# Reordering the head of the state-space scan in an eight-core decoder kernel

**Profile.** The page is one execution under the profiler, slowest core; times in us unless marked ns, Lnnn a source line. Parts: engine busy times, 40 slices in busy tenths (PEclk is TensorE's granted clock), DMA queues, the critical chain, the costliest instruction groups (busy, mean ns, idle before and its releaser), DMA issues.

```text
span 1175.3 us, 16139 instructions; the slowest of 8 cores (1155.8 to 1175.3 us)
## 1 busy us (share of the span) xinstructions
PE 1136.1 (97%) x6130; PEld 915.3 (78%) x6130; DVE 692.6 (59%) x1148; ACT 582.8 (50%) x1204; POOL 176.2 (15%) x176
## 2 busy tenths in 40 slices
PE   8999999999999999998998999999999999999988
PEld 8889778987789877987676788886777666669754
DVE  6587357973579745795278412144454579977623
ACT  6254675336754368443784311133344557765422
POOL 0100232002320023300243000000002124310000
PEclk9999999999999999999888888999999999999999
DMA  9113221512315113150628221253323355463210
GB/s 270 51 37 66 50 78 37 153 55 51 76 33 178 36 50 79 37 153 1 154 48 279 73 87 55 60 170 121 104 91 105 121 187 181 161 220 103 67 73 19
DMA packets 63631, 116.68 MB, mean 99 GB/s; under 512 B 25562, under 2 KB 47522, under 8 KB 59458
## 3 DMA queue, kind: packets, MB, share of 16 engines
q1 hardware_dynamic: 63554, 115.65, 32.4%
HBM read 102.27 MB, written 13.36 MB: 98 GB/s over the span
## 4 chain that ended last, share of the span: by engine, by line
PE 81%; DVE 8%; issue 4%; ACT 2%; DMA 2%; POOL 2%; SPq 0%; DVEq 0%; ACTq 0%; POOLq 0%
PE bank L567 12%; PE bank L568 11%; PE bank L569 11%; PE bank L2093 4%; PE bank L2095 4%; PE bank L2094 4%; PE bank L2116 4%; PE bank L2118 4%; PE bank L2117 4%; PE bank L2159 3%; PE bank L2169 3%; DVE xbc L1851 2%; PE bank L2155 2%; PE bank L859 2%; PE bank L971 2%
## 5 line engine op out<-in xcount | busy, mean ns | idle before, releaser
L2093 PE MATMUL bank<-uH,wxh 128*128 128x344 f32 x536 | 177.8, 332 | 10.0 <-DVE wxl L1758 7.4
L2094 PE MATMUL bank<-uL,wxh 128*128 128x344 f32 x536 | 172.5, 322 | 0.0
L2095 PE MATMUL bank<-uH,wxl 128*128 128x344 f32 x536 | 172.4, 322 | 0.0
L2093 PEld LDWEIGHTS bank<-uH,wxh 128*128 128x128 f32 x536 | 102.0, 190 | 14.4 <-issue 10.1
L2094 PEld LDWEIGHTS bank<-uL,wxh 128*128 128x128 f32 x536 | 101.9, 190 | 1.4 <-issue 1.4
L2095 PEld LDWEIGHTS bank<-uH,wxl 128*128 128x128 f32 x536 | 101.9, 190 | 0.0
L1851 DVE SCALAR_TENSOR_TENSOR xbc<-raw,cw,xbc 128x1035 f32<-128x1035 f32 x72 | 93.5, 1298 | 2.5
L558 DVE SCALAR_TENSOR_TENSOR wl<-wr,gk,wh 128x512 fp32r<-128x512 f32 x120 | 81.1, 747 | 9.2 <-ACT wh L547 8.8
L567 PE MATMUL bank<-wh,yh 128*128 128x512 f32 (+1 forms) x192 | 80.9, 421 | 1.9 <-DVE wl L555 0.8
L567 PE MATMUL bank<-wh,uqH 128*40 128x512 f32 (+1 forms) x200 | 80.5, 403 | 1.2 <-DVE uqL L515 1.2
L569 PE MATMUL bank<-wh,yl 128*128 128x512 f32 (+1 forms) x192 | 80.1, 417 | 0.0
(11 more groups left out here) (311 smaller groups left out, 2435.3 us busy)
## 6 DMA issues: line engine op xcount, KB each, us to landing
wr<-in_wblk SPq DMA_DIRECT2D x21, 2048.0 KB, 10.3
wx<-in_win SPq DMA_DIRECT2D x24, 512.0 KB, 5.6
mix<-scratch_acum SPq DMA_DIRECT2D x20, 512.0 KB, 4.5
wz<-in_wz SPq DMA_DIRECT2D x4, 2048.0 KB, 11.3
scratch_yT<-yT SPq DMA_DIRECT2D x20, 256.0 KB, 4.5
yin<-scratch_yT SPq DMA_DIRECT2D x10, 512.0 KB, 4.8
h<-in_xr SPq DMA_DIRECT2D x5, 512.0 KB, 5.8
scratch_h<-h SPq DMA_DIRECT2D x5, 512.0 KB
```

Of the source, the lines that this page charges most:

```text
L2093: pe.matmul(to, wxh[:, n % 3, k, :], high, start=(k == 0), stop=False)
L2094: pe.matmul(to, wxh[:, n % 3, k, :], low, start=False, stop=False)
L2095: last = pe.matmul(to, wxl[:, n % 3, k, :], high, start=False, stop=(k == KT - 1))
```

**Old kernel.**

| what | value |
|---|---|
| time, median of 3 runs | 1220.67 us (1168.42 to 1287.75) |
| the profiled execution's own time | 1177.1 us |
| its span, slowest core (core 3) | 1175.3 us |
| spans of the 8 cores | 1155.8 to 1175.3 us |
| mean granted TensorE clock of the cores | 0.963 to 0.989 |
| TensorE busy | 1136.1 us, 97% of the span |
| VectorE, ScalarE, GpSimd busy | 692.6, 582.8, 176.2 us |
| chain that ended last | TensorE 81%, VectorE 8%, issue 4% |

**Task.**

```python
proj = u @ in_w                                   # z (gate), xbc (x, B and C columns), dt
acc = conv_b + sum(xpad[:, k:k + L] * conv_w[k] for k in range(CONV_K))
xbc = silu(acc)
acum = cumsum(dt * A, axis=2)
decay_ls = exp(where(causal, seg, -inf))          # seg: differences of acum
cb = einsum('bclgn,bcsgn->bclsg', C, B)
y_diag = einsum('bclsgr,bcsgrp->bclgrp', cb[..., None] * decay_ls, xdt)
states = einsum('bcsgn,bcsgrp->bcgrpn', B, xdt * decay_end[..., None])
h = h * chunk_decay + states                      # scanned over the chunks
y = (y_diag + y_off + x * d_skip) * silu(z)
y = y * rsqrt(mean(y * y over a group) + EPS) * norm_w
```

**Patch.** Gate product 1 of the last group moves from the front of the first closing to the front of `("x", g)`, where the other groups have it. Twelve products of the tile of ones with itself, whose result nothing reads, are put between the last group's second opening and its first closing. In groups 1 to 3 VectorE makes the low part of column 4 ahead of the convolution of column 2, not behind it; in group 0 it makes it ahead of `softened()`. In every group ScalarE takes unit 0's x out before it takes the packed x.

```diff
+        COVER = 12
...
             if last:
-                return {0: [("z", g, 1)], 2: [("z", g, 2)], 4: [("z", g, 3)], 5: [("z", g, 4)], 6: [("z", g, 5)]}.get(u, [])
+                return {2: [("z", g, 2)], 4: [("z", g, 3)], 5: [("z", g, 4)], 6: [("z", g, 5)]}.get(u, [])
...
-            return columns + [("z", g, 0)] + ([("z", g, 1)] if g < NG - 1 else []) + [("x", g)]
+            return columns + [("z", g, 0), ("z", g, 1), ("x", g)]
...
                 for it in lead(g):
-                    evacuate(it)
+                    if it != ("x", g):
+                        evacuate(it)
...
                 take_unit(n0)
+                evacuate(("x", g))
                 decay(n0)
...
                     if n < 2:
                         low_x(n + 2)
+                    if g and f == 2:
+                        low_x(n + 2)
                     if not (g and f == 0):
                         convolve(n)
                     if n == 1:
                         steps()
                     if n == 2:
+                        low_x(n + 2)
                         softened()
-                    if (n >= 2 and g == 0 or f >= 2) and n + 2 < NG * CF:
+                    if f > 2 and n + 2 < NG * CF:
                         low_x(n + 2)
...
+            def keep_busy(count):
+
+                pe.wait_ge(q["yT_ready"], (NG - 1) * NY)
+                for x in range(count):
+                    pe.matmul(bank[:, 3, 0:P], ones[:, :], ones[:, :], start=True, stop=True)
...
                     for it in fill(g, u):
                         item(it)
+                    if u == 0 and g == NG - 1:
+                        keep_busy(COVER)
```

**Predicted.** TensorE, busy 97% of the span, was taken as the bound. 8 us at a steady clock, plus 3 us of clock on most cores and some 10 more on two, gave 1150 to 1160 us; predicted 1162, range 1142 to 1212.

**Outcome.** The edit saved 1.1% of the run time.

| | before | after |
|---|---|---|
| time, median (lowest to highest) of 4 runs each | 1196.10 us (1168.42 to 1287.75) | 1157.16 us (1154.70 to 1159.05) |
| after against before, comparable runs | | 0.9889, 95% interval 0.9849 to 0.9929 |
| the profiled execution: own time, span of the slowest core | 1177.1, 1175.3 us | 1159.05, 1157.3 us |
| spans of the 8 cores | 1155.8 to 1175.3 us | 1146.5 to 1157.3 us |
| mean granted clock of the cores | 0.963 to 0.989 | 0.983 to 0.993 |

The kernel is 1.1% faster, about 13 us.

The account below looks back on a forecast made before the run.

Parts of the forecast that it names:

- The sum at a steady clock: TensorE's savings at the fifth column, unit 0's x and the last group's head, with the clock's term left out: 8 us.
- VectorE has room and TensorE gets about 6 us back: Fifth column's low part ahead of a convolution in groups 1 to 3: of 7.4 us of TensorE waits, about 6 back.
- taking unit 0's x first shortens four waits by 1 us in all: TensorE's four waits of 2.6 us for unit 0's x get shorter by about 1 us in all.
- the head of the last group is worth only 1 us at a steady clock: Gate product fills the 3.20 us wait; first closing, needing its mix, starts near 560.1 instead of 561.27; twelve products lie in idle time.
- the 3.20 us wait lowers the clock behind it: Last group's head: clock 1.00 up to the wait, then a mean of 0.89 of 30 us on core 0, 3 us lost.
- 3 us on most cores: With no long idle at the last group's head, the clock's fall is smaller or gone: 3 us gained on most cores.
- the same wait keeps two cores at 0.81 until 730 us: Behind the last group's 3.20 us wait, cores 2 and 3, the slowest, stay near 0.81 until about 730 us.
- some 10 us more on the two that set the end: Clock gain on the two slowest cores once the long idle at the last group's head is gone: some 10 us more.
- The forecast of the time: Whole kernel: 1150 to 1160 us against the lowest time before, 1168.42; put a little higher for the median, at 1162 us.
- 0.38 was given to a gain of over 2%: Chances for the whole kernel: faster by over 2% 0.38, within 2% 0.56, slower by over 2% 0.06.
- The way to a slower kernel: Idle spot elsewhere, as before the second or third closing, holds every core at 0.81 for 180 us: about 1200 us.

**Why the prediction was right about the waits and wrong about the low clock.**

The main cause of the measured 1.1% is the low part of the fifth column's weights, made ahead of a convolution (in the first group ahead of another piece of VectorE's work). TensorE had stood four times before that column, 7.4 us in all, and all four waits went. With this part alone the kernel's steady time (span times granted clock) fell from 1145.2 to 1138.4 us; with the whole change less this part it stayed at 1144.2, where the whole had 1137.9. Filling those waits with products of the ones instead gained nothing (ratio 0.9991, 0.9976 to 1.0006), so it is the time that TensorE gets back which counts. The sum at a steady clock, 8 us, came near: 7.1 us with the whole change beside the kernel before on one chip (1145.0 to 1137.9).

- That VectorE has room and TensorE gets about 6 us back: right. It got 6.3 to 6.8. Of the 7.4 us some came back as waits for a bank (2.7 us on core 0, where 0.5 stood before), since ScalarE comes to that bank only after the column weights' DMA (3.28 us of waiting) and the gate weights' copy (3.60 us).
- That taking unit 0's x first shortens four waits by 1 us in all: about right, 0.5 to 0.7 us by the trace (each 0.52 us, after 0.77 in the middle groups). It was never run alone.
- That the head of the last group is worth only 1 us at a steady clock: right, and it was less. The reorder took away a wait of 3.20 us and brought 2.92 us of products of the ones and 1.02 us at the second closing. With only the head changed steady time was 1145.4 against 1145.2 us. The working had one thing wrong: it let the first closing begin when its mix is ready, 5.8 us after x, but the closing's first product reads only the state. Without the twelve products it ran 2.62 us after x, and the product with the mix 5.97 us after x; with them these are 5.36 and 6.32. So the twelve do not lie wholly inside what would be idle.
- That the 3.20 us wait lowers the clock behind it: right. With the wait filled by products of the ones and nothing else changed, all eight cores kept a higher clock from 540 to 580 us (mean 0.97 against 0.87) and the mean core lost 4.2 us less to it. "3 us on most cores" is the right size, but not all of it is this wait's: a core lost 3.8 us less to the clock with the whole change, only 1.2 us of these were lost again when the head's part of the change was left out, and with only the fifth column's low part made earlier a core lost 2.0 us less, though the fall at the head was still there. With only the head changed it lost 2.7 us less. The parts don't add up, and no run shows why.
- That the same wait keeps two cores at 0.81 until 730 us, and that this is where "some 10 us more on the two that set the end" come from: wrong. This is the step that failed. The trace of the kernel before already tells the two falls apart on core 3. Its clock fell at the wait to about half, was back at 1.00 for 9.5 us with TensorE busy throughout, then 0.66 for 5 us and 1.00 for 4 us, and only from 574 us on 0.81 (on core 2 the gap is less clear, 0.82 to 0.88 from 555.5 to 570 us and then 1.00 for 4 us):

```profile
552.00:555.50 3.50, 3.09 (x18) 2.26 (x17) 1.02 (x3) 2.63 (x11) 0.32 (x1) 0.51 0.00 0
555.50:565.00 9.50, 9.50 (x53) 6.44 (x52) 2.08 (x5) 6.53 (x18) 3.28 (x4) 1.00 0.00 0
...
574.00:730.00 156.00, 151.86 (x646) 118.87 (x645) 74.13 (x94) 67.94 (x117) 29.36 (x26) 0.81 0.40 116
```

Pairs of cores that lost as much turned up with the wait filled (6 of 10 executions), with the head changed alone (5 of 10) and with the whole change (2 of 4), and in one trace, of the whole change less the fifth column's part, such a pair stood at 0.81 from 450 to 550 us, before that wait's place. So the wait doesn't start them. What does stays open, and so does whether the fifth column's earlier low part makes them rarer: on the two chips that showed them they came in 3 of 16 executions with it and in 34 of 62 without it. On the third chip no kernel showed one in 28 executions.
- The forecast of the time: the sum by itself gave 1150 to 1160 us against 1168.42, that is 0.7 to 1.6% less, and the measured 1157.16 and 1.1% lie in the middle. That is partly luck: its "10 us more" was read from an execution of 1177.1 us, whose cores 2 and 3 stood at 0.81, and taken off a lowest time of 1168.42 us, which lies among those without such a pair (1164.0 to 1171.7 us). The steady 8 us and the 3 us of clock by themselves give 1157 us. Moreover 1162 us was set beside a median of 1220.67, which reads as 4.8%, and 0.38 was given to a gain of over 2%, which the sum bore out nowhere. 1220.67 was the median of 1168.42, 1220.67 and 1287.75; wherever the clocks of the cores are on record, an execution of over 1205 us had all four cores of a die at a low clock for long. The range of 1142 to 1212 held the time; its upper half was there for such executions, and none of the four runs after had one.
- The way to a slower kernel, an idle spot elsewhere that holds every core at 0.81 for 180 us: it didn't come. The wait at the second closing was 1.02 us, and the eight cores had 0.96 on the mean from 540 to 580 us. By its own terms (34 us less 8, on 1168.42) it would have been 1194 us and not 1200.

On the low clock the Trainium skill's "TensorE: Matmul & The Clock Gate" (Part 1: The HAM clock gate) tells of a peak-current limiter that takes a whole die to 13/16 of the clock once three of its four cores run dense products. 13/16 is the 0.81 of these traces. That it takes the die is not what the pairs show: the other cores of the same die stood at 1.00 in the same stretch. It does fit the longest executions: in one of the kernel before, of 1304.41 us, the four cores of one die had a mean clock of 0.81 to 0.83 and the others 0.99. No trace of such an execution is on record. By that rule every execution would stand at 0.81, since all eight cores run dense products; the undisturbed ones had a mean clock of about 0.99.

**What to carry to other kernels.**

Where the matrix engine is busy for 97% of the span, list its few waits with their counts: a wait of 1.9 us that comes back in every group is worth more than one of 3.2 us that comes once, and it is taken away by moving one short operation of a half-idle engine ahead of a long one. Filling an idle spot with products that nobody reads can hold the clock, but here it bought no measurable time where real work could fill the spot: it also held back a product that another engine was waiting for. When runs of an unchanged kernel scatter by 10%, forecast the change as a difference between executions of the same kind, and split each into steady time (span times mean granted clock) and the rest before naming a cause. A fall of the clock to 0.5 and one to 0.81 are two things until a trace shows the one leading into the other.

**What the runs showed of the hardware.**

Two neighbouring cores (0 and 1, 2 and 3, 4 and 5, or 6 and 7) go to a granted clock of 0.81 together for about 160 us (574 to 735 us in the trace before, 450 to 608 in one of the experiments) while most others stand at 1.00 for most of the time, and by span times clock each loses mostly 35 to 50 us in the whole execution. Two traces show the stretch itself; in the other executions a pair is told by what its cores lost. With the kernel before, such pairs came in 11 of 19 and 6 of 13 executions on two chips and in none of 13 on the third.

In the head after the change one VectorE multiply took four times as long as the same one before. Core 0 after, VectorE and then GpSimd, which multiplies packed x and makes `xdtd` at that moment:

```profile
556.51 1.84 DVE L1871 TENSOR_TENSOR mix<-mix,cbm 128x256 f32<-128x256 f32 x1 [1.34 <-ACT mix L1678]
```

```profile
556.03 1.04 POOL L1540 TENSOR_TENSOR xp<-xp,vec 104x512 f32<-104x512 f32 x1
557.03 1.03 POOL L1518 TENSOR_TENSOR xdtd<-xdt,dend 128x512 f32<-128x512 f32 x1
```

Before, on the same core, it took 0.43 us with GpSimd idle:

```profile
556.97 0.43 DVE L1868 TENSOR_TENSOR mix<-mix,cbm 128x256 f32<-128x256 f32 x1 [1.34 <-ACT mix L1677]
```

The long one, after the change, ends at 558.35, 0.29 us after GpSimd's second operation ends at 558.06, and TensorE's 1.02 us wait at the second closing hangs on it. With the head changed alone one operation of GpSimd lay across the same multiply, and it took 1.07 us and ended 0.28 us after that operation:

```profile
558.60 1.04 POOL L1540 TENSOR_TENSOR xp<-xp,vec 104x512 f32<-104x512 f32 x1
558.85 1.07 DVE L1869 TENSOR_TENSOR mix<-mix,cbm 128x256 f32<-128x256 f32 x1 [1.35 <-ACT mix L1678]
```

Without the twelve products of the ones the closing's first product ran early, GpSimd, which waits for it, was through with both the state and packed x by 553.54 us, and the multiply took 0.42 us again:

```profile
555.90 0.42 DVE L1871 TENSOR_TENSOR mix<-mix,cbm 128x256 f32<-128x256 f32 x1 [1.35 <-ACT mix L1678]
```

So the twelve products, by holding TensorE back, moved GpSimd's work onto VectorE's. The traces agree with the Trainium skill's "Trainium Architecture — The Big Picture" (What this means for kernel authors), by which VectorE and GpSimd share a port pair under an exclusive lock; that the lock is the reason is not shown by a run of its own.
